# Squares of the mixers' norms in bf16, summed by TensorE, and pooling groups from the widest on

## The diff under test

A norm of a mixer in layer 0 (all tiles), the last tile's norm of every other mixer, and the MLP's norms of tiles 0 to 2 in all layers are squared by ScalarE straight into h, whose rows are free by then, as bf16. Of these, the mixers' and those of the MLP in even layers are summed by TensorE (8 matmuls against ones in place of 1), and GpSimd sums the MLP's in odd layers from h. What held h's rows before the scaling now holds the squares too. The pooling groups run from the window of 16 down to that of 2, each with a window buffer that goes with its eviction buffer and is summed in place.

```diff
+    def in_h(l, which, j):
+        return (l, which, j) in FIRST or which == "mix" and (l == 0 or j == NT - 1) or which == "ffn" and j < 3
+
+    def on_pe(l, which, j):
+        return in_h(l, which, j) and ((l, which, j) in FIRST or which == "mix" or which == "ffn" and l % 2 == 0)
...
+    def h_taken(w, l, which, j):
+        if which == "ffn":
+            w.wait_ge(GRP, (l, "U", j, 3) if l % 2 == 0 else (l, "Db", j, 3))
...
+        elif which == "mix" and l > 0:
+            w.wait_ge(GRP, (l - 1, "1", 3, j, 7))
...
+    ZORDER = (3, 2, 1, 0)
+    def zq(g):
+        return (3 - g) % 2
# TensorE
-            if (l, which, j) in FIRST:
+            if on_pe(l, which, j):
                 for k in range(KC):
-                    w.wait_ge(*first_square(which, j, k))
+                    w.wait_ge(*square_of(l, which, j, k))
                     ins = pe.matmul(PS(b, n), lhsT=ones[:], rhs=hs(k, c0, n), start=(k == 0), stop=(k == KC - 1))
...
-            for g in range(4):
+            for g in ZORDER:
                 proj(l, "Z", j, g, Z0[l], AEV, (l, "z", j, g))
# ScalarE
-                if (l, which, j) in FIRST:
-                    if not on_dve(j, k):
+                if in_h(l, which, j):
+                    if not on_dve(l, which, j, k):
+                        h_taken(w, l, which, j)
...
                         act.activation(out=hs(k, c0, n), in_=xs(k, c0, n), func=AF.Square).then_inc(*SQ.inc((l, which, j, k)))
...
-            if j == 2:
-                w.wait_ge(GRP, (l, "W1", "mm", NT - 1, KC - 1))
             if j >= 2:
                 squares(l, "ffn", j - 2, range(KC))
# VectorE
-            for g in range(4):
+            for g in ZORDER:
                 zsave(g)
                 if g == 3:
                     windows3()
                 pooled(g)
-                if g < 2:
-                    hist(g + 2)
+                if g >= 2:
+                    hist(g - 2)
# GpSimd
         def norm(l, which, j):
-            n = norm_span(l, which, j)[1]
-            presum((l, which, j), n, sq_terms(n, [(l, which, j, k) for k in range(KC)]), (l, which, "sq", j))
+            if on_pe(l, which, j):
+                return
+            c0, n = norm_span(l, which, j)
+            keys = [(l, which, j, k) for k in range(KC)]
+            terms = [(hs(k, c0, n), (SQ, key)) for k, key in enumerate(keys)] if in_h(l, which, j) else sq_terms(n, keys)
+            presum((l, which, j), n, terms, (l, which, "sq", j))
...
-            for g in range(3):
+            for g in ZORDER[1:]:
                 windows(l, j, g)
```

More of the change, by code:

```diff
@@ L360, in build_program, with on_dve, square_of @@
     V_TILE, Z_TILE = {0: 3, 2: 4}, {0: 4, 2: 3}
[L362 to L367, removed]
+    def in_h(l, which, j):
+        return (l, which, j) in FIRST or which == "mix" and (l == 0 or j == NT - 1) or which == "ffn" and j < 3
+    def on_pe(l, which, j):
+        return in_h(l, which, j) and ((l, which, j) in FIRST or which == "mix" or which == "ffn" and l % 2 == 0)
+    def on_dve(l, which, j, k):
+        return l == 0 and which != "ffn" and j == 0 and k % 2 == 1
+    def square_of(l, which, j, k):
+        return (DSQ if on_dve(l, which, j, k) else SQ), (l, which, j, k)
+    def h_taken(w, l, which, j):
+        if which == "ffn":
+            w.wait_ge(GRP, (l, "U", j, 3) if l % 2 == 0 else (l, "Db", j, 3))
+        elif which == "fin":
+            w.wait_ge(GRP, (l, "1", 3, j, 7))
+        elif which == "mix" and l > 0:
+            w.wait_ge(GRP, (l - 1, "1", 3, j, 7))
+        elif (l, which, j) == (0, "mix", 4):
+            w.wait_ge(GRP, (0, "Zx", 0, 3))
+        if which == "mix" and l in V_TILE:
+            if j == V_TILE[l]:
+                w.wait_ge(OV, (l, 1))
+            if j == Z_TILE[l]:
+                w.wait_ge(ZO, (l, 0))
     def h_free(j):
@@ L443, in slab_last @@
         if what == "EC":
-            return (l, "poolw", NT - 1, 3)
+            return (l, "poolw", NT - 1, 0)
         if what == "DG":
@@ L448, in slab_last @@
             return (l, "W" if l % 2 == 0 else "W1" if what == "OA" else "W2", "mm", NT - 1, KC - 1)
-        return (l, what, NT - 1, 3)
+        return (l, what, NT - 1, 0 if what == "Z" else 3)
     def pe_prog(pe, w):
@@ L730, in squares @@
                 ready = [(XUP, ev)] if ev is not None else [(XEIN, 0)] if which == "xe" else [(XIN[j], j)]
-                if (l, which, j) in FIRST:
-                    if not on_dve(j, k):
-                        w.wait_ge(*((XIN0B, 0) if (which, j) == ("mix", 0) and k >= 4 else ready[0]))
+                if in_h(l, which, j):
+                    if not on_dve(l, which, j, k):
+                        h_taken(w, l, which, j)
+                        w.wait_ge(*((XIN0B, 0) if (l, which, j) == (0, "mix", 0) and k >= 4 else ready[0]))
                         act.activation(out=hs(k, c0, n), in_=xs(k, c0, n), func=AF.Square).then_inc(*SQ.inc((l, which, j, k)))
@@ L780, in even @@
                 squares(l, "ffn", j - 2, range(KC))
-            for g in range(4):
+            for g in ZORDER:
                 b = bank[(l, "Z", j, g)]
-                q = g % 2
+                q = zq(g)
                 w.wait_ge(GRP, (l, "Z", j, g))
-                if g >= 2:
-                    w.wait_ge(DMX, (l, "pooled", j, g - 2))
+                if g < 2:
+                    w.wait_ge(DMX, (l, "pooled", j, g + 2))
                 elif j > 0:
-                    w.wait_ge(DMX, (l, "pooled", j - 1, g + 2))
+                    w.wait_ge(DMX, (l, "pooled", j - 1, g - 2))
                 if j > 0:
@@ L805, in even @@
                 if c == 0:
-                    w.wait_ge(DMX, (l, "ya", j - 1, 0) if j > 0 else (l, "zhist", 0, 3))
+                    w.wait_ge(DMX, (l, "ya", j - 1, 0) if j > 0 else (l, "zhist", 0, 0))
                 else:
@@ L1054, in first_squares @@
             for k in range(KC):
-                if on_dve(j, k):
+                if on_dve(0, which, j, k):
                     w.wait_ge(*((XEIN, 0) if which == "xe" else (XIN0B, 0) if k >= 4 else (XIN[0], 0)))
@@ L1074, in hist @@
             def hist(g):
[L1076 to L1079, removed]
+                q = zq(g)
+                if g < 2:
+                    w.wait_ge(DMX, (l, "pooled", j, g + 2))
+                    w.wait_ge(DMX, (l, "zsave", j, g + 2))
                 elif j > 0:
-                    w.wait_ge(DMX, (l, "pooled", j - 1, g + 2))
-                    w.wait_ge(DMX, (l, "zsave", j - 1, g + 2))
+                    w.wait_ge(DMX, (l, "pooled", j - 1, g - 2))
+                    w.wait_ge(DMX, (l, "zsave", j - 1, g - 2))
                 if j > 0:
@@ L1086, in hist @@
                 w.wait_ge(STP, l)
-                if l > 0 and g < 2:
-                    w.wait_ge(DO[g + 2], (l - 1, 0))
+                if l > 0 and g >= 2:
+                    w.wait_ge(DO[g], (l - 1, 0))
                 sth = BUF(4, 240).rearrange("p (g s r) -> p g s r", g=4, s=4)
@@ L1105, in pooled @@
             def pooled(g):
-                q, ww = g % 2, 2 << g
-                f = win_buf(g, g)
+                q, ww = zq(g), 2 << g
+                e = -win_at(g, g)
                 w.wait_ge(*((DMX, (l, "win", j, 3, 3)) if g == 3 else (WINS, (l, j, g, g))))
@@ L1110, in pooled @@
                 if j == 0:
-                    dve.scalar_tensor_tensor(out=MX(4 + g, hh), in0=WIN(f, 331, hh), scalar=1.0 / ww, in1=ZEXT(q, 331, hh), op0=ALU.mult,
+                    dve.scalar_tensor_tensor(out=MX(4 + g, hh), in0=WIN(q, 331 + e, hh), scalar=1.0 / ww, in1=ZEXT(q, 331, hh), op0=ALU.mult,
                                              op1=ALU.subtract).then_inc(*DMX.inc((l, "pooledh", j, g)))
-                    dve.scalar_tensor_tensor(out=segs(MX(4 + g, TS, hh), 4), in0=segs(WIN(f, 0, 316), 4)[:, :, 15:79], scalar=1.0 / ww,
+                    dve.scalar_tensor_tensor(out=segs(MX(4 + g, TS, hh), 4), in0=segs(WIN(q, 1, 316), 4)[:, :, 14 + e:78 + e], scalar=1.0 / ww,
                                              in1=segs(ZEXT(q, 0, 316), 4)[:, :, 15:79], op0=ALU.mult,
@@ L1118, in pooled @@
                 w.wait_ge(GRP, (l, "W", "mm", j - 1, KC - 1))
-                dve.scalar_tensor_tensor(out=MX(4 + g), in0=WIN(f, 15, 512), scalar=1.0 / ww, in1=ZEXT(q, 15, 512), op0=ALU.mult,
+                dve.scalar_tensor_tensor(out=MX(4 + g), in0=WIN(q, 15 + e, 512), scalar=1.0 / ww, in1=ZEXT(q, 15, 512), op0=ALU.mult,
                                          op1=ALU.subtract).then_inc(*DMX.inc((l, "pooled0" if j == 1 else "pooled", j, g)))
@@ L1123, in pooled @@
                     w.wait_ge(DMX, (l, "pooled0", j, g))
-                    dve.tensor_tensor(out=tmp, in0=WIN(f, 15, 16), in1=pt(C_ICNT + g * 16, 16), op=ALU.mult).then_inc(*DMX.inc((l, "edge", j, g)))
+                    dve.tensor_tensor(out=tmp, in0=WIN(q, 15 + e, 16), in1=pt(C_ICNT + g * 16, 16), op=ALU.mult).then_inc(*DMX.inc((l, "edge", j, g)))
                     w.wait_ge(DMX, (l, "edge", j, g))
```

(31 more changed lines are left out.)

## What the kernel has to compute

```python
def rms_norm(x, g):
    xf = x.astype(jnp.float32)
    y = xf * lax.rsqrt(jnp.mean(xf * xf, axis=-1, keepdims=True) + EPS)
    return (y * g.astype(jnp.float32)).astype(x.dtype)
...
for layer in range(DEPTH):
    h = rms_norm(x, norm_mix_g[layer])
    if layer % 2 == 0:      # z = h @ w_in; u, v from gelu(z[:2A]); pooled = multiscale_pool(z[2A:])
        y, v_rows, pool_rows = even_mixer(h, ...)   # y = concat([ya, yb]) @ w_out
    else:
        y, c_rows, d_rows = odd_mixer(h, ...)
    x = x + y
    h = rms_norm(x, norm_ffn_g[layer])
    x = x + jnp.square(jax.nn.relu(h @ w_ff1[layer])) @ w_ff2[layer]
return rms_norm(x, final_norm_g), ...
# multiscale_pool, group g of window w: (csum[t+1] - csum[t+1-w]) / cnt - x[t]
```

## Baseline

| | |
|---|---|
| time, median of 3 runs | 3201.0 us (3200.09 to 3201.88) |
| profiled execution: its time, its span | 3200.02 us, 3198.5 us on the slowest core |
| spans of the cores | 3182.7 to 3198.5 us |
| TensorE busy | 3016.9 us (94%), 15855 matmuls |
| VectorE busy | 1615.2 us (51%) |
| ScalarE busy | 962.3 us (30%) |
| GpSimd busy | 604.3 us (19%) |
| GpSimd's sums (L1528), not the last of each | 225, 278.1 us, 1236 ns each |
| GpSimd's window sums (L1575) | 60, 66.5 us, 1109 ns each |

### Its profile

The page is one execution under the profiler, slowest core; times in us unless marked ns, Lnnn a source line. Parts: engine busy times, 40 slices in busy tenths (PEclk is TensorE's granted clock), DMA queues, the critical chain, the costliest instruction groups (busy, mean ns, idle before and its releaser), DMA issues.

```text
span 3198.5 us, 46386 instructions; the slowest of 8 cores (3182.7 to 3198.5 us)
## 1 busy us (share of the span) xinstructions
PE 3016.9 (94%) x15855; PEld 1438.7 (45%) x15855; DVE 1615.2 (51%) x2760; ACT 962.3 (30%) x1634; POOL 604.3 (19%) x537
## 2 busy tenths in 40 slices
PE   6888999999898999999998999999988999999996
PEld 2334444444334444444443444454543445455453
DVE  5765433335455754343466664333444567443345
ACT  4443211123453331111333431111235433121123
POOL 2453000012331320000233330000223214000013
PEclk8999999999899999999999999999999999999998
DMA  9105123031533113031130042131143403113102
GB/s 218 14 1 80 19 35 53 1 53 20 119 98 52 27 27 53 1 53 27 27 64 8 12 69 35 19 53 27 27 76 107 92 14 53 27 27 53 19 22 106
DMA packets 115009, 151.13 MB, mean 47 GB/s; under 512 B 21344, under 2 KB 81632, under 8 KB 114528
## 3 DMA queue, kind: packets, MB, share of 16 engines
q0 software_dynamic: 78448, 103.14, 20.3%
q1 hardware_dynamic: 36336, 45.03, 4.8%
HBM read 227.20 MB, written 17.02 MB: 76 GB/s over the span
## 4 chain that ended last, share of the span: by engine, by line
PE 81%; DVE 5%; POOL 4%; DMA 4%; issue 3%; ACT 3%; another core or an unknown queue 0%; DVEq 0%; POOLq 0%; ACTq 0%; SPq 0%
PE ps L685 32%; PE ps L669 32%; PE ps L496 9%; PE ps L577 3%; POOL acc L1528 2%; PE ps L565 2%; PE ps L588 1%; DVE h_sb L1048 1%; DMA ws<-cscr 1%; PE ps L507 1%; DMA ring<-w_in_even 1%; DMA cscr<-ws 1%; POOL ws L1575 1%; ACT sqb L724 1%; DVE ws L1159 0%
## 5 line engine op out<-in xcount | busy, mean ns | idle before, releaser
L669 PE MATMUL ps<-h_sb,ring 128*128 128x512 bf16 (+4 forms) x5120 | 1049.0, 366 | 9.4 <-DVE ws L1432 3.7
L685 PE MATMUL ps<-ws,ring 128*128 128x512 bf16 (+4 forms) x5120 | 1043.0, 364 | 0.0
L1064 DVE TENSOR_TENSOR x_sb<-ps,x_sb 128x512 f32<-128x512 f32 (+4 forms) x880 | 518.2, 647 | 720.2 <-PE ps L685 687.1
L980 ACT ACTIVATE ws<-ps 128x512 f32<-128x512 f32 (+4 forms) x640 | 362.6, 568 | 1396.4 <-PE ps L669 1285.1
L669 PEld LDWEIGHTS ps<-h_sb,ring 128*128 128x128 bf16 x5120 | 502.7, 98 | 542.8 <-issue 16.0
L685 PEld LDWEIGHTS ps<-ws,ring 128*128 128x128 bf16 x5120 | 500.8, 98 | 529.8
L1432 DVE TENSOR_TENSOR ws<-ws 128x512 bf16<-128x512 f32 (+4 forms) x640 | 409.3, 654 | 452.4 <-ACT ws L980 451.3
L496 PE MATMUL ps<-h_sb,ring 128*128 128x512 bf16 (+6 forms) x2240 | 486.2, 376 | 44.9 <-DVE x_sb L1064 21.8
L496 PEld LDWEIGHTS ps<-h_sb,ring 128*128 128x128 bf16 x2240 | 221.0, 100 | 300.3 <-issue 87.8
L1503 POOL DMA_DIRECT2D ring<-w_ff x64 | 52.7, 824 | 1437.9 <-PE ps L669 1199.9
L1528 POOL TENSOR_TENSOR acc<-acc,sqb 128x512 f32<-128x512 f32 (+4 forms) x225 | 278.1, 1236 | 78.3 <-ACT sqb L724 53.4
(11 more groups left out here) (122 smaller groups left out, 1192.1 us busy)
## 6 DMA issues: line engine op xcount, KB each, us to landing
ring<-w_ff POOLq DMA_DIRECT2D x64, 1024.0 KB, 10.1
ws<-cscr SPq DMA_DIRECT2D x40, 543.0 KB, 4.6
ring<-w_in_odd POOLq DMA_DIRECT2D x10, 1024.0 KB, 13.6
yT<-ws SPq DMA_DIRECT2D x32, 256.0 KB, 2.1
ring<-w_in_even POOLq DMA_DIRECT2D x6, 1024.0 KB, 13.2
x_sb<-xin POOLq DMA_DIRECT2D x3, 2048.0 KB, 55.7
cscr<-ws SPq DMA_DIRECT2D x40, 136.0 KB
ring<-w_out_even POOLq DMA_DIRECT2D x4, 1024.0 KB, 28.8
```

Of the source, the lines that this page charges most:

```text
L669: ins = pe.matmul(PS(b, n), lhsT=RA(s, k, c % 4), rhs=hs(k, c0, n), start=(k == 0), stop=(k == KC - 1))
L685: ins = pe.matmul(PS(bs[o - o0], n), lhsT=RB(s, k % 4, o), rhs=ACTB(k, n), start=(k == 0), stop=(k == KC - 1))
L980: act.activation(out=RT(q, n), in_=PS(bank[(l, "1", p, j, c)], n), func=AF.Relu).then_inc(*AEV.inc((l, "relu", p, j, c)))
L1064: dve.tensor_tensor(out=xs(o, c0, n), in0=PS(bank[(l, *name, "mm", j, o)], n), in1=xs(o, c0, n), op=ALU.add).then_inc(*XUP.inc((l, *name, ...
```

## Forecast, written ahead of the run

The prediction took TensorE, 94% busy with idle time only in the mixers, as the limit. It summed 36 us of waits plus 12 us of clock minus 18 us of matmuls to 30 us, giving 3171 us (3152 to 3193).

## On the chip

Run time went down by 0.82%.

The change made the kernel faster: the ratio of its time to the time before is 0.9918, with a 95% interval of 0.9897 to 0.994. Of 3201.3 us that is 3175 us, a gain of 26 us. When the same kernel was run again, in other executions, the ratio was 0.9928 (0.9905 to 0.9951).

A forecast was written before the change was run, and what follows sets the result against it.

The forecast's parts named there:

- the pooling order: Layers 0 and 2: widest group's four VectorE window sums move to the tile's start; 4 to 6 us per tile having it.
- The sum: Whole kernel: 36 us of waits gone, plus 12 us of clock, minus 18 us of added matmuls, a gain of 30 us.
- Waits gone: TensorE's waits for residual adds (21.8 us), pooled groups (14.0), pooling evictions (4.7) and smaller ones (about 55): 36 us gone.
- The clock: 12 us more gained because the granted clock, 0.91 in the layer 0 and 2 mixer stretches, falls less often.
- The price of the matmuls: 12 times 7 matmuls added on TensorE for the moved norm sums; 32 take 6.91 us, so 18 us.
- The limit: In layers 0 and 2, a tile cannot be shorter than TensorE's work in it, whatever the two parts gain.

## Afterwards

### Why the prediction was right, and which half of its reason was not

**The time.** Forecast 3171 us (3152 to 3193) with 0.86 for faster; measured 0.9918 of 3201.3, or 3175 us. The gain of 26 us stands against 30 forecast. Gains below are in the mean span of a core: 3191.3 us before, 3164.5 and 3161.3 us in two runs of the whole change.

**The main cause.** ScalarE no longer waits for GpSimd: with the sums left on GpSimd, that alone took 19 of some 27 us. Before, eight squares went through two float32 buffers, and each waited for a GpSimd add of 1.28 us; ScalarE's instructions run in program order, so its evictions waited too. ScalarE in layer 0 on core 3, in order of time, before:

```profile
177.97 1.13 ACT L724 ACTIVATE sqb<-x_sb 128x512 f32<-128x512 f32 x2
184.92 1.15 ACT L724 ACTIVATE sqb<-x_sb 128x512 f32<-128x512 f32 x2 [5.82 <-DVE x_sb L1064]
187.17 0.63 ACT L724 ACTIVATE sqb<-x_sb 128x512 f32<-128x512 f32 x1 [1.10 <-POOL acc L1528]
188.58 0.63 ACT L724 ACTIVATE sqb<-x_sb 128x512 f32<-128x512 f32 x1 [0.78 <-POOL acc L1528]
190.00 0.63 ACT L724 ACTIVATE sqb<-x_sb 128x512 f32<-128x512 f32 x1 [0.79 <-POOL acc L1528]
191.69 0.63 ACT L724 ACTIVATE sqb<-x_sb 128x512 f32<-128x512 f32 x1 [1.06 <-POOL acc L1528]
192.22 1.07 ACT L791 ACTIVATE ws<-ps 128x512 f32<-128x512 f32 x2
```

After:

```profile
170.76 4.25 ACT L766 ACTIVATE h_sb<-x_sb 128x512 bf16<-128x512 f32 x8
178.24 0.60 ACT L823 ACTIVATE ws<-ps 128x512 f32<-128x512 f32 x1 [3.22 <-PE ps L527]
```

Eight squares took 14.3 us (of which 5.8 waiting for x) and held two finished Z groups, the inputs of the pooling, back (L791); now they take 4.25 us and ScalarE waits for TensorE. With the pooling order new in both kernels and the sums on GpSimd in both, moving the squares to bf16 rows of their own took the mean core span from 3189.3 to 3170.4 us, 19 us. Summing those squares on TensorE took it on to 3164.5 us (3161.3 in the second run), 6 to 9 us: the norm comes sooner and with it the residual adds behind it (TensorE's wait for them is 20.6 us with the sums on GpSimd, 9.1 us without). This second step takes away more waits than the first, but its 84 matmuls take most of that back: in the two even mixers (mean of the cores) TensorE's waits sum to 59.6 us with the pooling order alone, to 47.2 with the squares moved and to 29 with the sums on TensorE too.

**The half that failed: the pooling order.** The prediction gave 4 to 6 us in every tile of the even layers to each of the two parts; both together gave 20.6 us over four tiles of layer 0 and 14.5 us over the five of layer 2. (Taken twice for each of these tiles, 4 to 6 us would also have been far more than the 36 us of waits in its own sum.) With the norms changed and the old pooling order kept the mean core span was 3155.4 and 3159.2 us in two runs, no worse than the whole change (3164.5 and 3161.3); with the new pooling order and the old norms it was 3189.3 us of 3191.3. The waits that the order was to take away, for the pooled groups (14.0 us) and the pooling evictions (4.7 us), were read as its price. The order was only the last link: the Z groups were evicted late because ScalarE was still squaring, and the window sums began late because GpSimd was still adding squares. In the same tile, whose V began at 160.46 us, GpSimd ends its sum of squares and goes straight on to the windows:

```profile
192.87 1.27 POOL L1528 TENSOR_TENSOR accb<-acc,sqb 128x512 bf16<-128x512 f32 x1 [0.20 <-ACT ws L791]
194.09 2.74 POOL L1575 TENSOR_TENSOR ws<-ws 128x512 f32<-128x512 f32 x2
```

With the norms changed and the old order kept it has no sum of squares there and waits for the Z eviction alone. V began at 152.32 us, and the windows start 27 us behind it instead of 34:

```profile
178.96 1.04 POOL L1590 TENSOR_TENSOR ws<-ws 128x512 f32<-128x512 f32 x1 [31.99 <-ACT ws L817]
```

In that kernel the wait of 14.0 us for the pooled groups fell to 0.7 us. How it divides between the squares and the sums is not shown: no run has the old order with the squares moved and their sums still on GpSimd. Each of the two parts takes this wait away, so their gains do not add; and the new order by itself puts other waits in its place (in layer 2 on one core 8.4 us of waits for pooled groups went, and 6 us came back as waits for the Z evictions).

**The sum.** Waits gone: 36 us forecast. On core 3, from tile 1 of layer 0 and from the start of layer 2 to the first MLP matmul, they fell from 34.2 to 11.7 and from 26.4 to 14.3 us, 35 us; over the whole span it was only 25.6 us (169.5 to 143.9), as TensorE waits 7 us longer for the MLP's first weights and 4 us longer for the odd layers' rows, which the prediction left out. The clock: 12 us forecast. TensorE's busy time without the norms' matmuls fell by 12.3 us (busy 3012.6 to 3017.9 us in all, the norms' matmuls 23.4 to 41.0), with the same matmuls; 11 us of it lie in the V, Z and U matmuls of the even layers' tiles 1 to 4 (187.3 to 176.5 us). In one such tile the granted clock was 0.57 for 4 us after a wait of 3.5 us (mostly the lower of its two levels, half of full speed), and the 32 matmuls of V took 8.75 instead of 7.07 us; that wait is gone. The prediction gave no working for its 12 us, so that it came out is partly luck. The price of the matmuls: 18 us forecast; the norms' matmuls took 17.6 us more, and leaving the 84 out saved 12.5 to 15.7 us. 25.6 + 12.3 - 17.6 is 20.3 us, of the 21.3 us that core 3 gained.

**The limit.** That a tile cannot be shorter than TensorE's work in it held: tiles 2 to 4 of layer 0 take 40 us with gaps of at most 1 us, and taking the 84 matmuls away then shortens the kernel by 12.5 to 15.7 us, most of their length.

### What to carry to other kernels

When a fast engine that runs in program order feeds a slow one through two buffers, the slow one's pace is charged to everything queued behind the fast one; look for free space to write ahead into before moving the sum itself. When two parts of a change aim at waits on the same chain, do not add their gains: ask of each wait what released it, and what held that releaser, and that one's own releaser too. Once a stage has become TensorE's own work, matmuls that would have been free in its gaps cost most of their length.

### What the runs showed of the hardware

In this kernel GpSimd and VectorE slow each other when both add float32 rows of SBUF. In the old order the four window sums of the widest group ran on VectorE when GpSimd had finished; in the new one they run beside GpSimd's. Tile 1 of layer 0 on core 3, before, VectorE and then GpSimd:

```profile
106.71 3.11 DVE L1159 TENSOR_TENSOR ws<-ws 128x526 f32<-128x526 f32 x4
...
98.41 1.04 POOL L1575 TENSOR_TENSOR ws<-ws 128x514 f32<-128x514 f32 x1 [0.75 <-ACT ws L791]
```

After:

```profile
98.71 3.77 DVE L1174 TENSOR_TENSOR ws<-ws 128x526 f32<-128x526 f32 x4
102.59 1.34 DVE L1136 SCALAR_TENSOR_TENSOR mix<-ws 128x512 bf16<-128x512 f32 x1
...
100.61 4.22 POOL L1586 TENSOR_TENSOR ws<-ws 128x518 f32<-128x518 f32 x3 [52.82 <-ACT ws L823]
```

Four sums on VectorE went from 3.11 to 3.77 us: the first three took 0.70 us each as before, the fourth, begun while GpSimd was adding, 1.35. One pooled group took 1.34 us where the others take 0.69. The three adds on GpSimd took 1.30 to 1.32 us each instead of 1.04 (the 4.22 us of their row hold the gaps between them). Over the whole of core 3 GpSimd's window sums of 512 to 518 columns took 1.04 us on average where VectorE did not compute beside them (35 of them, before) and 1.30 us where it did for most of their time (28, after). So some of what the new order gains by overlap it pays back. The Trainium skill, in "GPSIMD Engine Reference", "Key points", has the two share their SBUF interfaces, with contention where VectorE has two SBUF inputs; the trace agrees, with the numbers above. Its section "Performance versus the Vector engine" has a float32 add take about twice as long on GpSimd as on VectorE; here the window sums, each engine alone, took 1.04 us against 0.70, one and a half times as long.
